# The end of a row gather: which slots VectorE sums, when that sum joins x, where the root table is loaded, and the spacing of the weight tiles

## The edit

VectorE's slots in the last block become those with remainder 1 by four instead of 3, so the block's last slot is TensorE's. A new `fold` multiplies VectorE's sum by the gate and adds it to x as soon as its last slot is in and x is loaded; `update` then handles only what PSUM holds. The square root's table is loaded by an explicit instruction ahead of the wait in two norms and in the end of the stick-breaking attention. The nominal length of a weight tile in the first half goes from 4.2 to 4.12.

```diff
--- before.py
+++ after.py
@@ -1106,11 +1106,11 @@
 
     def here(self, n):
 
-        return self.share > 0 and n >= self.alone and n % self.share == self.share - 1
+        return self.share > 0 and n >= self.alone and n % self.share == 1
 
     def added(self, n):
 
-        own = (n + 1 - self.alone) // self.share if self.share and n >= self.alone else 0
+        own = (n + self.share - 1 - self.alone) // self.share if self.share and n >= self.alone else 0
         return (self.s_own, own) if self.here(n) else (self.s_pv, n + 1 - own)
 
     def bank(self, half):
@@ -1258,22 +1258,24 @@
                                                op0=ALU.mult, op1=ALU.add)
             ins.then_inc(self.s_own, 1)
 
+        def fold(b):
+
+            dve.wait_ge(self.s_own, (self.n - self.alone) // self.share)
+            for half in range(2):
+                c = slice(512 * half, 512 * half + 512)
+                ch.then(dve.tensor_tensor(self.acc[:, c], self.acc[:, c], self.grow[:, c], ALU.mult))
+            ch.sync()
+            dve.wait_ge(self.s_x, 16 * (b + 1))
+            ch.link(dve.tensor_tensor(self.h[b][:, :], self.h[b][:, :], self.acc[:, :], ALU.add))
+
         def update(b):
             last = (b + 1) * SLOTS - 1
             dve.wait_ge(*self.added(last))
-            if self.here(last):
-                dve.wait_ge(*self.added(last - 1))
             dve.wait_ge(self.s_x, 16 * (b + 1))
             for half in range(2):
                 c = slice(512 * half, 512 * half + 512)
-                if self.here(last):
-                    out = self.acc[:, c]
-                    ch.link(dve.tensor_tensor(out, self.bank(half), out, ALU.add))
-                    ch.link(dve.tensor_tensor(out, out, self.grow[:, c], ALU.mult))
-                else:
-                    out = self.tmp
-                    ch.link(dve.tensor_tensor(out, self.bank(half), self.grow[:, c], ALU.mult))
-                dve.tensor_tensor(self.h[b][:, c], self.h[b][:, c], out, ALU.add).then_inc(self.s_y, 2)
+                ch.link(dve.tensor_tensor(self.tmp, self.bank(half), self.grow[:, c], ALU.mult))
+                dve.tensor_tensor(self.h[b][:, c], self.h[b][:, c], self.tmp, ALU.add).then_inc(self.s_y, 2)
                 dve.wait_ge(self.s_y, 4 * b + 2 * half + 2)
         tail = self.tails[0]
         first, second = self.route(dve, ch, 0), self.route(dve, ch, 1)
@@ -1320,11 +1322,9 @@
             if s == 1 and b:
                 yield place + 0.5 * self.us
                 update(b - 1)
-        yield self.at(self.n + 0.5)
-        for q in range(self.n - G, self.n):
-            if self.here(q):
-                add(q)
-        yield self.at(self.n + 1.5)
+        yield self.at(self.n + 0.2)
+        fold(len(self.blocks) - 1)
+        yield self.at(self.n + 0.6)
         update(len(self.blocks) - 1)
 
     def act(self, act):
@@ -1542,6 +1542,7 @@
         self.ss = K.sb(K.phase, name + "_sums", [P, 2, self.nb])
         self.s_act, self.s_dve = K.sem(name + "_on_act"), K.sem(name + "_on_dve")
         self.roots = self.nb + 1
+        self.last = fin is not None and lag == 0.0
         self.added = (self.s_dve, 1 + self.nb)
         self.done = (self.s_act, self.roots * (1 if fin is None else 2) + self.nb)
 
@@ -1549,6 +1550,8 @@
         nb, r = self.nb, 0
         yield self.at
         root = {"scale": 1.0 / D, "bias": self.K.eps[:, 0:1]}
+        if self.last:
+            act.preload_act_table_set("sqrt_and_others")
         for b in range(nb):
             for sem, value in ready(b):
                 act.wait_ge(sem, value)
@@ -2923,7 +2927,7 @@
     K.tri_r = K.sb(ctx, "tri_rounded", [P, P], F32R)
     K.ones_r = K.sb(ctx, "ones_rounded", [P, P], F32R)
     K.s_next = [K.nc.alloc_semaphore(name=f"next_weights_landed{r}") for r in range(2)]
-    first = Half(K, ctx, 0, 2, None, 16.0, 11.0, 4.2, 8.0, 4.2, 1)
+    first = Half(K, ctx, 0, 2, None, 16.0, 11.0, 4.12, 8.0, 4.2, 1)
     K.tag = "_a"
     stage_first(K, first, x)
     K.recycle()
```

## What the kernel has to compute

```python
def expert_block(args):                       # 128 rows at a time, 128 experts for each row
    hb, eb, gb = args
    a = gelu(einsum('td,ted->te', hb, u_tab[eb]), approximate=False)
    w = gb * a
    return einsum('te,ted->td', w, v_tab[eb])
x = x + gate2 * peer_mixer(h2, ...)           # end of the first block
x = rms_norm(x, final_g)
# second block
u = rms_norm_2(x, norm1_w);  proj = u @ w_in; ...   # attention of two kinds
y = concat([y_diff, rms_norm_2(y_sb, sb_out_norm_w)]);  x = x + y @ w_out
x = x + (silu(n @ w_gate) * (n @ w_up)) @ w_down    # n = rms_norm_2(x, norm2_w)
```

## The kernel as it stood

| what | value |
|---|---|
| median of 3 runs | 2362.72 us (2362.11 to 2369.01) |
| profiled execution, its own time / span | 2364.64 / 2362.8 us |
| busy: TensorE / VectorE / ScalarE / GpSimd | 90% / 64% / 42% / 40% |
| gathered rows | 512 indirect transfers, 540.59 MB, all queues 726.76 MB |
| last dot product of the gather starts | 1920.87 us |
| first matmul of the last stage | 1945.38 us |
| mean granted TensorE clock | 0.974 of full speed |

### One profiled run, no edit

One profiled execution on the slowest core, in us unless ns is written; L12 is line 12 of the kernel. 1 busy time (PEld: TensorE's weight loads), 2 busy tenths in 40 slices (PEclk: granted clock), 3 DMA queues, 4 the chain that ended last, 5 costly groups with the idle time before them and its releaser, 6 DMA issues. The chain is left out here.

```text
span 2362.8 us, 24970 instructions
## 1 busy us (share of the span) xinstructions
PE 2127.9 (90%) x8631; PEld 1393.9 (59%) x8631; DVE 1506.8 (64%) x2989; ACT 993.9 (42%) x2306; POOL 939.2 (40%) x696
## 2 busy tenths in 40 slices
PE   7998888999999777786999998898999989898999
PEld 4787676555555323332666444565666667777887
DVE  5758456789895677755677975676777763472111
ACT  3215534434333222232543578445334345465443
POOL 3532003343434433443333433333344306235887
PEclk9998899999999999999999999999999999999999
DMA  7730045999999999999999999999999963103554
GB/s 272 265 116 1 1 189 215 394 419 410 420 405 394 420 419 421 420 419 420 388 395 367 416 417 333 396 393 381 420 419 420 419 258 146 72 1 118 180 184 160
DMA packets 111082, 726.76 MB, mean 308 GB/s; under 512 B 12520, under 2 KB 13547, under 8 KB 29803
## 3 DMA queue, kind: packets, MB, share of 16 engines
q0 software_dynamic: 74800, 540.59, 56.1%
q1 hardware_dynamic: 35520, 184.43, 20.7%
q10 hardware_dynamic: 634, 0.14, 0.0%
HBM read 716.45 MB, written 8.66 MB: 307 GB/s over the span
## 5 line engine op out<-in xcount | busy, mean ns | idle before, releaser
L1386 PE MATMUL ps<-uv_ring_a,expert_diag_a 128*128 128x512 f32 x1920 | 891.0, 609 | 129.1 <-ACT expert_diag_a L1362 110.6
L1151 POOL DMA_INDIRECT uv_ring_a<-in_peer_uv_dram,expert_idx x512 | 587.0, 1146 | 930.2 <-PE ps L1386 895.8
L1303 DVE CUSTOM_DVE_ANT_0 uv_ring_a<-uv_ring_a,x_rows 128x1024 f32<-128x1024 f32 x512 | 620.5, 1220 | 156.8 <-DMA uv_ring_a<-in_peer_uv_dram,expert_idx 156.0
L1386 PEld LDWEIGHTS ps<-uv_ring_a,expert_diag_a 128*128 128x128 f32 x1920 | 359.3, 193 | 568.7 <-issue 356.8
L1347 ACT ACTIVATE expert_gelu_a<-expert_dot_a 128x2 f32<-128x2 f32 x256 | 52.1, 204 | 766.0 <-DVE expert_dot_a L1303 765.8
L1476 DVE TENSOR_TENSOR w_low_a<-w_raw,w_high_a 128x1024 fp32r<-128x1024 f32 x142 | 173.5, 1223 | 186.9 <-ACT w_high_a L1468 186.3
L1476 POOL TENSOR_TENSOR w_low_b<-w_raw,w_high_b 128x1024 fp32r<-128x1024 f32 x96 | 229.3, 2392 | 157.6 <-ACT w_high_b L1468 104.5
L1468 ACT CAST w_high_a<-w_raw 128x1024 fp32r<-128x1024 f32 x146 | 151.0, 1038 | 90.2 <-PE ps L1489 71.0
L1362 ACT ACTIVATE expert_diag_a<-ident,expert_weight_a 128x128 f32<-128x128 f32 x480 | 169.2, 395 | 6.4 <-PE ps L1386 5.9
L1468 ACT CAST w_high_b<-w_raw 128x1024 fp32r<-128x1024 f32 x98 | 102.8, 1052 | 110.0 <-PE ps L1489 78.0
L1353 ACT ACTIVATE expert_weight_a<-expert_gelu_a,expert_gate 128x1 f32<-128x1 f32 x512 | 123.0, 287 | 8.9
(11 more groups left out here) (475 smaller groups left out, 3483.3 us busy)
## 6 DMA issues: line engine op xcount, KB each, us to landing
w_raw<-in_w_gu_dram SPq DMA_DIRECT2D x44, 1024.0 KB, 7.5
w_raw<-in_w_in_dram SPq DMA_DIRECT2D x24, 1024.0 KB, 5.8
w_raw<-in_w_down_dram SPq DMA_DIRECT2D x22, 1024.0 KB, 6.9
w_raw<-in_w_out_dram SPq DMA_DIRECT2D x16, 1024.0 KB, 7.7
w_raw<-in_w_peer_q_dram SPq DMA_DIRECT2D x16, 1024.0 KB, 9.4
in_raw<-in_w_in_dram SPq DMA_DIRECT2D x20, 512.0 KB, 6.8
uv_ring_a<-in_peer_uv_dram,expert_idx POOLq DMA_INDIRECT x512, 13.9
swab<-in_w_ada_dram SPq DMA_DIRECT2D x13, 512.0 KB, 6.6
```

The costliest lines, as they stand in the source:

```text
L1151: pool.indirect_dma_start(out=self.ring[:, n % self.RING, :], out_offset=None, in_=K.uv, in_offset=bass.IndirectOffsetOnAxis(ap=K.idx[self ...
L1303: dve.tensor_tensor_reduce(u, u, self.h[b][:, :], 1.0, 0.0, ALU.mult, ALU.add, self.a[:, s:s + 1]).then_inc(self.s_dot, 1)
L1386: ins = nc.tensor.matmul(self.bank(half), self.diag[q % self.DIAGS][:, :], self.ring[:, n % self.RING, D + 512 * half:D + 512 * half + 512 ...
```

## On the chip

The kernel now needs 0.91% more time.

| kernel | median us | ratio to before, 95% interval |
|---|---|---|
| before (5 runs beside it) | 2363.27 | |
| after (5 runs) | 2383.66 | 1.0091 (1.0077 to 1.0105) |

The account below looks back on a forecast made before the run. The prediction took transfers to bound the gather until about 1910 us, with TensorE nearly full. It summed 0 to 3 us won at the gather's end and 1.1 later to about 2 us: 2360.5 us, between 2353 and 2367.

Parts of the forecast that it names:

- The failed step: Gather: transfers hold it until about 1910 us, all loads are needed in either kernel, so last rows land about the same time.
- The term that was mis-sized: Whole first half: the spacing shifts the order of some 800 us of work, adding or taking a few microseconds.
- The end of the gather stage: After the last rows: two of six chained VectorE operations and a table load leave the end, winning 0 to 3 us.
- The step that the two last feed-forward products go ahead of the last sum: End of gather stage: closer tiles, 7.84 nominal us, put both last feed-forward products ahead of the gather's last product.
- TensorE's last row product: End of gather stage: expected to end near 1931 us, two microseconds before all TensorE's work ended in the kernel before.
- The root's table: Last stage's only chain: the load at 2129.4 us, between squares and root, is worth 1.1 of its 1.28 us.
- The way to slower that was named: Gather's end: VectorE's last dot products wait behind feed-forward pieces, end slips 8 us, 2371 us; chance of slower 0.09.

## Afterwards

### Why the prediction was wrong

It forecast 2360.5 us, between 2353 and 2367; measured were 2383.66. The main cause is the closer spacing of the weight tiles, 4.12 nominal us instead of 4.2: with it alone the kernel before took 2395.45 us beside 2363.17, and with the spacing put back the gather of the changed kernel took 1512.0 us, against 1512.9 before and 1537.3 with the whole change.

- **The failed step: that all loads are needed in either kernel, so that the last rows land at about the same time.** The last dot product of the gather started at 1943.2 instead of 1920.9 us. The step took the transfers for the limit everywhere because they were full from 1880 to 1910 us. Between slots 376 and 440 they were not: 0.97 busy before, 0.91 after, and 25.4 us went there; from 1570 to 1595 us alone it was 0.90 before and 0.60 after. In the whole stretch GpSimd waited 151.2 us instead of 126.5 for TensorE to free ring buffers.
- **The term that was mis-sized.** The prediction allowed "a few microseconds" for the changed order of work, which looks enough for a shift of 7.84 nominal us in all, three slots. The gather alone grew by 24.4 us.
- **What happened there.** Every engine issues its pieces in order of their places in nominal us, so a shift changes the program only where it carries a piece past another one. The feed-forward norm of rows 0 to 255 stood at 1043.4 nominal us, 0.54 behind the gelu of slots 400 and 401; the turn of its rows stood at 1051.4, 0.22 behind TensorE's row products of slot 402. The 32 tiles of the projections ahead of them moved both by 2.56, past these neighbours. The fills that keep TensorE busy during the norm are tied to slots 402 and 404 and did not move along. TensorE idled 7.62 us in the norm, the row product and the turn after it took 6.62 us together instead of 3.89, and then 6.3 us of filling ran while rows were ready to be added.
- **What the runs show of it.** With the fills moved by one pair of slots, slots 376 to 440 took 227.7 us instead of 237.9. With eight tiles of the kernel before closer by 0.64 nominal us in all, the same picture came back, and 2379.3 us beside 2364.48. With the changed kernel's 32 projection tiles put back to 4.2 and its 66 feed-forward tiles left closer, it took 2368.32 us beside 2364.48. The table cuts the stretch in three (one profiled execution each, us from dot product to dot product):

| kernel | slots 376 to 400 | 400 to 412 | 412 to 440 |
|---|---|---|---|
| before | 74.4 | 41.2 | 97.0 |
| the whole change | 83.7 | 50.9 | 103.4 |
| the change, spacing put back | 79.2 | 39.9 | 94.9 |
| the change, feed-forward tiles alone closer | 77.9 | 41.5 | 101.5 |
| the change, fills moved with the norm | 84.0 | 42.1 | 101.6 |
| the change, both fills left out | 83.7 | 44.9 | 105.4 |
| before, eight output tiles closer | 75.0 | 47.7 | 97.1 |
| before, all tiles closer | 81.8 | 54.1 | 98.5 |

The middle column is longest in the three kernels whose norm has changed sides while the fills stayed (47.7 to 54.1 us), less with the fills left out (44.9), and 39.9 to 42.1 in the others. Moving the fills returned 8.7 of the 9.7 us that the change lost there, leaving them out 6.0.

- **The clock in it.** From 1560 to 1580 us the granted clock was 1.00 of 2.4 GHz before and 0.74 after: it fell while TensorE idled, and from 1568 to 1577 us it was 0.50, 1.2 GHz. The Trainium skill, TensorE: Matmul & The Clock Gate, section "What's actually happening", says that the slow state is the default and that activity releases it. The trace agrees: 1.98 us for a row's products with the fill ahead of them, 3.78 without.
- **The end of the gather stage: 0 to 3 us forecast, 2.8 won.** From the last dot product to the end of the feed-forward additions it took 17.55 us instead of 20.31. The step that the two last feed-forward products go ahead of the last sum was right: they ended 3.8 us after the last dot product's start instead of 12.3. TensorE's last row product ended after 7.3 us, where the forecast had 10.1. The order of the products alone wins nothing: with the closer spacing alone they ended after 5.8 us, and the stage's end took 20.5. Nor are the other parts enough without the closer spacing: with tiles at 4.2 and the rest of the change kept, VectorE's update stood ahead of the feed-forward's low rows, TensorE idled 4.33 us, the next stage began 28.3 us after the last dot product instead of 24.5, and the kernel took 2372.39 us beside 2363.17.
- **The root's table: 1.1 us forecast, 0.9 measured.** The load took 1.28 us and now lies before the squares; squares to turn took 3.63 us instead of 4.55. The Trainium skill, ScalarE: Activation LUTs, section "What ACT_TABLE_LOAD costs", gives about 1283 ns for the load and about 1380 ns for a drain. The load agrees; the drain does not show: before, the squares ended at 2129.42, the load started at 2129.43, and the root started at 2130.73.
- **The way to slower that was named, VectorE's last dot products waiting behind feed-forward pieces, was not it.** Slots 440 to 511 took 229.6 us, before 231.0. Nor was it the new slots of VectorE: with the spacing put back they left the gather at 1512.0 us.

What stays open: the fills explain the middle column alone. The 9.3 us by slot 400 and the 6.4 us from slot 412 on have no mechanism shown. The first column is long with the projections' tiles closer, but neither with the eight output tiles alone nor with the feed-forward tiles alone, which leaves the 24 input tiles; VectorE's new slots add 4.8 us there, all but 1.5 of which are made up by slot 440 when the spacing is put back. The last column is long where the new slots and closer feed-forward tiles come together.

### What to carry to other kernels

In a hand-woven kernel a spacing constant is not a small dial: list the pieces that it moves past one another, and with what margin, before putting a price on it. Anything tied to a position in another stream, such as filling products, has to move along with the work that it covers. An idle stretch is not a loss by its length: compare the time between useful pieces of work, here 7.4 and 7.6 us, before counting it. A limit read in one stretch holds for that stretch; the price of a change in order lies in the stretch where the limiting engine already has gaps.

### What the runs showed of the hardware

- The part ahead of the gather took from 404.8 to 415.1 us in eight profiled executions, though all kernels issue the same work there. In the two longest the granted clock from 240 to 290 us was 0.73 (415.1 us) and 0.80 (410.2 us), in the six others 0.86 or 0.93 (404.8 to 408.1 us). A difference of a few microseconds in a total therefore says little by itself and has to be read in the stretch where it arises.
- A fill that no longer covers the pause had a price beyond the pause: after 7.6 us without work, four products took 3.78 us instead of 1.98, and the turn 2.84 instead of 1.91.
